# Two small tiles allocated ahead of the weight buffers of a hybrid decoder layer

### What is the reference?

```python
def reference(x, ...):                       # x: 1 x 2048 x 1024 float32, one layer
    h = rms_norm(x, norm1_w)
    proj = h @ w_in                          # 1024 -> 3592
    hq, hf, hi, hg, fq, fk, fv, ff = split(proj)   # seven of 512 columns, ff of 8
    o_a = hgrn2_mixer(hq, hf, hi, hg, ...)   # 4 heads, gated linear recurrence
    o_b = fox_mixer(fq, fk, fv, ff, ...)     # 8 heads of 64, causal attention with forget gates
    x = x + concat(o_a, o_b) @ w_out         # 1024 -> 1024
    u = relu(rms_norm(x, norm2_w) @ w_up)    # 1024 -> 4096
    return x + (u * u) @ w_down              # 4096 -> 1024
```

### Which lines change?

`rstd` (64 bytes in each partition) and `decay` (16) are allocated ahead of `raw`, `w_hi` and `w_lo` instead of behind them. `raw` and the weight buffers begin further up by what the two take; `x_raw`, `x_hi` and all of the arena begin where they did; `g_own` to `kv` move by `decay`. Every instruction stays.

```diff
         self.w1 = sb("w1", [P, DT])
+        self.rstd, self.decay = sb("rstd", [P, TT]), sb("decay", [P, HH])
         raw = sb("raw", [P, PAIRS, 2, BANK])
         self.raw = [raw[:, k] for k in range(PAIRS)]
         self.w_hi = [sb(f"w_hi{k}", [P, DT, cols], F32R) for k, cols in enumerate((BANK, BANK + FH))]
         self.w_lo = [sb(f"w_lo{k}", [P, DT, cols], F32R) for k, cols in enumerate((BANK, BANK + FH))]
-        self.rstd = sb("rstd", [P, TT])
         self.g_own, self.v_own, self.fox = (sb(n, [P, OWN, BANK]) for n in ("g_own", "v_own", "fox"))
 
 
         self.within, self.q_decayed = sb("within", [P, HH, OWN, P]), sb("q_decayed", [P, HH, OWN * P])
-        self.kv, self.decay = sb("kv", [P, HH, P]), sb("decay", [P, HH])
+        self.kv = sb("kv", [P, HH, P])
         self.s0, self.s1 = sb("s0", [P, HH, P]), sb("s1", [P, HH, P])
```

### Where does the old version spend its time?

One profiled execution on the slowest core, in us unless ns is written; L12 is line 12 of the kernel. 1 busy time (PEld: TensorE's weight loads), 2 busy tenths in 40 slices (PEclk: granted clock), 3 DMA queues, 4 the chain that ended last, 5 costly groups with the idle time before them and its releaser, 6 DMA issues.

```text
span 742.3 us, 11476 instructions; the slowest of 8 cores (737.0 to 742.3 us)
## 1 busy us (share of the span) xinstructions
PE 732.4 (99%) x4415; PEld 641.3 (86%) x4415; DVE 445.2 (60%) x725; ACT 397.1 (53%) x589; POOL 169.7 (23%) x222
## 2 busy tenths in 40 slices
PE   9999999999999999999999999999999999999998
PEld 8888989899999977888888888888879899988896
DVE  4698646767575774555544445546876666664541
ACT  4685545354433455776766665758544555554330
POOL 5023542535351300331313132232300000000000
PEclk9999999999999999999999999999999999999999
DMA  8985757663656598668609162737246677865611
GB/s 238 297 254 147 167 192 196 158 157 110 166 135 155 120 271 187 180 160 237 166 34 209 53 165 68 160 72 183 87 148 193 197 222 226 245 188 173 177 50 57
DMA packets 59126, 122.42 MB, mean 165 GB/s; under 512 B 4160, under 2 KB 33088, under 8 KB 57152
## 3 DMA queue, kind: packets, MB, share of 16 engines
q1 hardware_dynamic: 59072, 121.69, 60.5%
HBM read 106.93 MB, written 14.75 MB: 164 GB/s over the span
## 4 chain that ended last, share of the span: by engine, by line
PE 81%; DMA 7%; DVE 4%; issue 2%; ACT 2%; POOL 2%; SPq 2%; DVEq 0%; ACTq 0%; POOLq 0%
PE banks L119 17%; PE banks L121 17%; PE banks L120 17%; PE banks L2001 4%; PE banks L2000 4%; PE banks L1998 4%; PE banks L1899 3%; DMA p_x_tok<-in_x_tok 3%; DMA raw<-in_weights 2%; PE banks L1913 2%; PE banks L583 2%; PE banks L1889 2%; PE banks L1868 2%; PE banks L1890 1%; PE banks L1920 1%
## 5 line engine op out<-in xcount | busy, mean ns | idle before, releaser
L119 PE MATMUL banks<-w_hi,x_hi 128*128 128x512 f32 (+1 forms) x632 | 223.8, 354 | 1.4 <-DVE p_normed L959 1.4
L121 PE MATMUL banks<-w_hi,x_lo 128*128 128x512 f32 (+1 forms) x632 | 221.2, 350 | 0.0
L120 PE MATMUL banks<-w_lo,x_hi 128*128 128x512 f32 (+1 forms) x632 | 221.0, 350 | 0.0
L119 PEld LDWEIGHTS banks<-w_hi,x_hi 128*128 128x128 f32 x632 | 119.1, 188 | 17.9 <-DVE p_normed L959 1.6
L121 PEld LDWEIGHTS banks<-w_hi,x_lo 128*128 128x128 f32 x632 | 118.9, 188 | 17.1
L120 PEld LDWEIGHTS banks<-w_lo,x_hi 128*128 128x128 f32 x632 | 119.1, 188 | 15.9
L279 DVE TENSOR_TENSOR w_lo<-raw,w_hi 128x1024 fp32r<-128x1024 f32 x48 | 57.0, 1226 | 25.2 <-ACT w_hi L264 24.9
L264 ACT CAST w_hi<-raw 128x1024 fp32r<-128x1024 f32 x48 | 48.3, 1047 | 27.1 <-DMA raw<-in_weights 16.1
L1393 POOL TENSOR_TENSOR a_kd<-a_key,a_kd 128x512 f32<-128x512 f32 x14 | 18.1, 1293 | 135.1 <-ACT a_kd L1446 135.1
L330 ACT CAST x_hi<-x_raw 128x1024 fp32r<-128x1024 f32 x30 | 31.4, 1046 | 29.9 <-PE banks L121 23.9
L334 DVE TENSOR_TENSOR x_lo<-x_raw,x_hi 128x1024 fp32r<-128x1024 f32 x30 | 37.2, 1240 | 15.3 <-ACT x_hi L330 15.2
(11 more groups left out here) (256 smaller groups left out, 1616.6 us busy)
## 6 DMA issues: line engine op xcount, KB each, us to landing
raw<-in_weights SPq DMA_DIRECT2D x99, 512.0 KB, 5.9
x_raw<-in_x_t SPq DMA_DIRECT2D x30, 512.0 KB, 6.5
p_x_tok<-in_x_tok SPq DMA_DIRECT2D x16, 512.0 KB, 7.7
keys<-p_turned SPq DMA_DIRECT2D x16, 512.0 KB, 5.9
a_cb<-gate_sums SPq DMA_DIRECT2D x8, 1024.0 KB, 7.5
kst<-keys SPq DMA_DIRECT2D x14, 512.0 KB, 7.1
values<-p_v_stage SPq DMA_DIRECT2D x16, 256.0 KB, 5.2
a_v_raw<-values SPq DMA_DIRECT2D x4, 1024.0 KB, 13.5
```

The source lines that it names most:

```text
L119: nc.tensor.matmul(out, l_hi, r_hi, start=first, stop=False)
L120: nc.tensor.matmul(out, l_hi, r_lo, start=False, stop=False)
L121: return nc.tensor.matmul(out, l_lo, r_hi, start=False, stop=last)
```

### How fast was the old version?

| | |
|---|---|
| time, median of 3 | 741.71 us (741.38 to 743.15) |
| span of the profiled execution, slowest core (core 3) | 742.3 us |
| its other cores | 737.0 to 741.5 us |
| TensorE matmul (PE) | 732.4 us busy, 99% |
| TensorE weight load (PEld) | 641.3 us, 86% |
| VectorE, ScalarE, GpSimd | 445.2, 397.1, 169.7 us |
| granted TensorE clock, mean | 0.998 to 1.000 over the cores |
| matmuls of L119, L120, L121 | 632 each, 354, 350, 350 ns |
| chain that ended last | PE 81%, DMA 7%, DVE 4%, issue 2% |

### Faster or slower?

Change in run time: -0.65%.

The changed kernel took 737.85 us (median of five, 735.95 to 738.41); the kernel before, in the same comparison, 741.38 to 743.18 us. The ratio is 0.9935 with a 95% interval of 0.9924 to 0.9947: some 4.8 us less. It is inside the range, and 1.9 us less gain than the 6.7 us of the sum. In some executions the cores of one die or of both were granted a lower clock (0.81 to 0.96; 755 to 833 us); these, and one of the kernel before at 799.20 us, are left out of all times and ratios here.

The account below looks back on a forecast made before the run. TensorE, busy 99% of the span, was taken to bound the kernel. From 741.7 us, 960 x 0.007 = 6.7 us less, against at most 0.8 us lost in up blocks and possibly some tenths; predicted 735.2 us, range 733.0 to 739.0.

Parts of the forecast that it names:

- the range: The predicted span of the whole kernel's time, 733.0 to 739.0 us, around 735.2 us.
- the sum: Slot 0 holds 1,056 products; without HQ and FQ, 960, each 0.007 us quicker: 6.7 us less.
- the byte modulo 256 counts: Slot 2 begins at a_u's byte modulo 256; slot 0, once agreeing, should gain 0.0065 to 0.0075 us a product.
- the place: Rival: slot 2 is fast by its place in memory; time stays 741.7 us; chance of within 0.3%: 0.10.
- slot 1 keeps its mean: Slot 1's 2,080-byte rows step through all multiples of 32 before as after, so its mean should stay.
- up blocks in slot 0: Two up blocks, loading weights and streaming a_ht, lose at most 192 x 0.004 = 0.8 us.
- waiting for the first loads: HQ and FQ, 48 products each in slot 0, wait for first loads and are not counted, leaving 960.

### Why was the prediction right, and where its size was off?

The weights are held in one of three buffers, slots 0 to 2; the change moves slots 0 and 1 by 96 bytes. The main cause of the 4.8 us is the pace of the products of 512 columns whose weights lie in slot 0: with the change, their streamed weights and loaded activations begin at the same byte modulo 256. The median time from the start of one to the start of the next fell from 234 to 227 ns, in the projections and in the down blocks, while the same products in slot 1 (233 and 232 in the projections, 231 and 232 in the down blocks) and slot 2 (227 and 227) kept theirs to 1 ns. The shift of the load buffer is not needed for it: with the weights shifted and that buffer left, the ratio was again 0.9935, and slot 0 at 227 ns.

**That the byte modulo 256 counts, and not the place.** The forecast read this from down blocks of the kernel before, of which those in slot 2 already had the agreement and ran 3% quicker. That was a comparison of buffers in different parts of the memory, and it could have been the place. With the activations moved by 96 bytes and the weights left, slot 0 went to 227 ns and slot 2 lost its lead (227.4 to 233.3 on average): it is the relation of the two. The kernel took 738.45 us. Nor could those blocks tell 256 from 128 or 64, since the 160 bytes of slot 0 are a multiple of none of them; that it is 256 came out only afterwards, when weights 128 bytes off gave 232 ns and 739.48 to 741.95 us.

Why the pace depends on where the two operands begin, by 7 of 234 ns, was not shown. With just the high part of the activations agreeing with slot 0, and just the low part with slot 2, the products of both slots had medians of 231 to 233 ns in the down blocks, which neither the tile in the array nor the one loaded next explains.

**That slot 1 keeps its mean.** It did: 233.5 and 233.1 ns in the projections, 232.2 and 232.4 in the down blocks. Its rows of 2,080 bytes step through all distances, so a shift only exchanges them.

**That up blocks in slot 0, which load weights and stream 256 columns of activations, lose up to 0.8 us.** They lost nothing: 119.9 ns from start to start before and after. The forecast had read 284 ns in slot 2 against 280, which are recorded durations of matmuls that overlap; in slot 0 these rose by 1.0 ns (281.9 to 282.9 over the eight cores), and what a matmul costs did not follow.

**The sum, 960 products times 0.007 us.** This was the whole gain: every product in slot 0 but those of the first two groups, at 7 ns each. It is the term that was mis-sized, twice. First, the average gain of a projection product was 5.9 ns (235.7 to 229.8), not 7: the quick pace comes in after a start and is broken where other work stands between. After the change the first product of an unbroken row averages 249 ns (253 before), the second to sixth 228 to 231, the thirteenth to the twenty-third 226.7. Second, the sum counted the gain of FK's products in the first 105 us, and the slowest cores kept hardly any of it. (HQ and FQ, which it left out as waiting for the first loads, hardly waited: in the profile before, TensorE was busy for 59.1 to 60.0 us of the 60 from 10 to 70 us on every core. But they stand ahead of the same point.) This is the timeline of PE at FK (the keys) of one early tile: the kernel before on an undelayed core (1) and on its slowest one (3), and then the changed kernel on an undelayed (1) and on a delayed core (4).

```profile
104.88 0.40 PE L119 MATMUL banks<-w_hi,x_hi 128*128 128x512 f32 x1
```

```profile
105.94 0.50 PE L119 MATMUL banks<-w_hi,x_hi 128*128 128x512 f32 x1 [1.36 <-DVE p_normed L959]
```

```profile
103.08 0.39 PE L119 MATMUL banks<-w_hi,x_hi 128*128 128x512 f32 x1
```

```profile
106.24 0.50 PE L119 MATMUL banks<-w_hi,x_hi 128*128 128x512 f32 x1 [1.46 <-DVE p_normed L959]
```

The undelayed core comes to this product 1.8 us earlier than before. The delayed ones wait there for normed keys, at 105.9 and 106.2 us. Over the eight cores, those that wait there reach the product at 105.8 to 107.6 us before and 105.8 to 106.7 after, the others at 104.5 to 105.6 before and 103.1 to 103.5 after. What stands behind the wait is a load of token rows. This is the chain of the kernel before, from 75 to 112 us of its slowest core, and the same load in the chain of the delayed core after:

```profile
77.59 6.86 DMA p_x_tok<-in_x_tok
...
88.61 11.84 DMA p_x_tok<-in_x_tok
...
105.19 0.70 DVE p_normed L959
105.94 0.50 PE banks L119
```

```profile
89.15 11.60 DMA p_x_tok<-in_x_tok
```

The load is not longer there: on the undelayed core after it took 11.0 us, but was issued at 85.5. What issues it later on some cores was not traced to its start.

A core that waits for a transfer there only waits longer when its products are quicker. Of the 1,056 products in slot 0, 192 stand ahead of this point, so 864 count; 864 times 5.9 ns is 5.1 us. From this product to the last matmul the five cores without a further wait took 628.9 to 629.1 us before, and all eight 623.8 to 624.0 after, 5.1 less. The quickest core gained 6.4 us; the slowest core of the timed executions (735.95 to 738.41 against 741.38 to 743.18 us) gained 4.8, and the interval of the ratio, 3.9 to 5.6 us, holds the 5.1.

### What carries over to other kernels?

Where TensorE is busy all the time (99% here), compare the distance between the starts of like products across buffers before looking for waits; a steady difference between two buffers, here 234 against 227 ns, is worth a look at where they begin. An allocation order that lets streamed and loaded operands begin at the same byte modulo 256, both parts of a split operand alike, added no instruction here and took 4.8 us off; a row length that is no multiple of 256 (2,080 bytes in slot 1) left the average at 232.2 to 233.5 ns. Take what a matmul costs from the starts (0.23 us apart in the down blocks) and not from the recorded durations (0.39). Count the gain only from the last point at which the slowest core waits for a transfer.

### What did the runs show of the hardware that was not expected?

- The pace of products of 512 columns, 128 loaded, at a granted clock of 1.00, depends on the distance in bytes of the two operands modulo 256: a median of 227 ns at 0, 232 at 128, 234 at 160, and 232 at 96 (233.3 on average).
- Agreement of one pair alone did not bring 227 ns everywhere: with only one of the two loaded parts in agreement, the products had medians of 231 to 233 ns in slots 0 and 2, those of the agreeing pair too. In slot 1 the one row in eight that agrees had a median of 231 ns in the down blocks, before and after (231.5) alike, and in the projections 233 before and 227 after.
- Where weights are loaded and 256 columns of activations are streamed, agreement was no help: 120 ns a product in slot 2, which agrees, 118 in slot 1, 120 in slot 0 before and after it came to agree.
- In all five executions of the changed kernel one core of each pair (0 and 1, 2 and 3, 4 and 5, 6 and 7) had a span 2.3 to 5.7 us longer than the other, and which of the two it was changed between executions. The cause is open.
